# Prompt attention: the output product formed transposed, with values stationary and the exponentials moving as two fp32r parts

## What was changed

k, q and v are loaded by head (blocks of 64 columns) straight into the tiles with the extra columns, which takes GpSimd's copies away; q is scaled when it leaves PSUM. v is split into a high and a low fp32r part. ScalarE writes the exponentials a second time as the fp32r high part, GpSimd subtracts to get the low part, and "weigh" becomes three fp32r products per step (high v x high p, low v x high p, high v x low p), with v stationary and up to 512 queries moving. The result is transposed, 65 partitions x 512 queries; per group ScalarE copies it to SBUF and TensorE turns it back before VectorE divides.
The product now follows its score by four steps and not two, across the ends of heads, and the rings are six deep. The turns of the next head's k move from the third query group's last four steps on, one a step and with one PSUM bank (two before), those of q to every second step of the last group. In a turn VectorE takes over one of ScalarE's two copies.

```diff
--- before.py
+++ after.py
@@ -118,8 +118,11 @@
+        aug = HEAD_DIM + 3
+        self.k_first, self.q_first, self.v_first = overlay(
+            ("k_first", [P, 2, PROMPT_TILES, aug], F32), ("q_first", [P, 2, PROMPT_TILES, aug + 3], F32),
+            ("v_first", [P, 2, PROMPT_TILES, HEAD_DIM], F32))
+        self.kqv_loaded = [m.sems(x, 2) for x in ("k_first_loaded", "q_first_loaded", "v_first_loaded")]
...
-                for n, b in enumerate((Z_KA, Z_QA, Z_VA)):
-                    src = z[b, 0:SEQ, 0:P].rearrange("(t p) c -> p t c", p=P)
-                    sp.dma_start(arena.kqv[:, n], src).then_inc(arena.kqv_loaded[n], 16)
+                for h in range(2):
+                    for n, (b, dst) in enumerate(((Z_KA, arena.k_first), (Z_QA, arena.q_first), (Z_VA, arena.v_first))):
+                        src = z[b, 0:SEQ, h * HEAD_DIM:(h + 1) * HEAD_DIM].rearrange("(t p) c -> p t c", p=P)
+                        sp.dma_start(dst[:, h, :, 0:HEAD_DIM], src).then_inc(arena.kqv_loaded[n][h], 16)
...
-    LAG = 2
-    P_RING = 4
-    TURNS = 3 * GROUPS
+    LAG, BACK = 4, 2
+    P_RING = 6
+    TURNS = 2 * GROUPS
...
-        raw = (arena.kqv, m.sb("raw1", [P, 3, T, P]))
-        q_aug = m.sb("q_aug", [P, 2, T, AUG + 3])
-        k_aug = m.sb("k_aug", [P, 2, T, AUG])
-        v_aug = m.sb("v_aug", [P, 2, T, HEAD_DIM + 1])
+        own_k, own_q = m.sb("k_aug", [P, 2, T, AUG]), m.sb("q_aug", [P, 2, T, AUG + 3])
+        own_v = m.sb("v_raw", [P, 2, T, HEAD_DIM])
+        v_hi = m.sb("v_hi", [P, 2, T, HEAD_DIM + 1], F32R)
+        v_lo = m.sb("v_lo", [P, 2, T, HEAD_DIM], F32R)
...
+        p_hi = m.sb("p_hi", [P, P_RING, BLK], F32R)
+        p_lo = m.sb("p_lo", [P, P_RING, BLK], F32R)
+        o_sb = m.sb("o_sb", [P, 2, BLK])
...
+        def all_steps(do):
+
+            do.split(0)
+            do.decay(0)
+            for c in range(TURNS):
+                do.turn(0, c)
             for u in MAX_UNITS[0]:
-                do.maximum(h, hh, u)
-            do.negate(h, hh, 0)
-            do.turn(h, hh, 2 * GROUPS)
-
-        def head(do, h, hh, last=False):
-
-            for n, (g, j) in enumerate(FIN):
-                do.score(h, hh, n)
-                if hh == 0:
-                    do.past(h, g, j)
-                steps = QG * (g + 1)
-                if g < GROUPS - 1:
-                    per = 3 if g == 0 else 2
-                    units = MAX_UNITS[g + 1][per * j:per * (j + 1)]
-                    for u in units:
-                        do.maximum(h, hh, u)
-                    if units and units[-1] == MAX_UNITS[g + 1][-1]:
-                        do.negate(h, hh, g + 1)
-                elif not last:
-                    if j == 0:
-                        do.decay(h + 1, 1 - hh)
-                    if j < 2 * GROUPS:
-                        do.turn(h + 1, 1 - hh, j)
-                    elif j < 2 * GROUPS + QG:
-                        do.maximum(h + 1, 1 - hh, MAX_UNITS[0][j - 2 * GROUPS])
-                        if j == 2 * GROUPS + QG - 1:
-                            do.negate(h + 1, 1 - hh, 0)
-                if n >= LAG:
-                    do.weigh(h, hh, n - LAG)
-                if j == steps - 1 and (g < GROUPS - 1 or not last):
-                    following = (h, hh, 2 * GROUPS + g + 1) if g < GROUPS - 1 else (h + 1, 1 - hh, 2 * GROUPS)
-                    do.turn(*following)
-            for n in range(N_FIN - LAG, N_FIN):
-                do.weigh(h, hh, n)
-
-        def all_heads(do):
-
-            start(do, 0, 0)
-            for h in range(HEADS):
-                do.pair_begins(h // 2)
-                head(do, h, h % 2, last=(h == HEADS - 1))
+                do.maximum(0, u)
+            do.negate(0, 0)
+            do.turn_max(0, 0)
+            ends = {}
+            for s in range(STEPS + LAG + BACK):
+                h, n = divmod(s, N_FIN)
+                if s < STEPS:
+                    g, j = FIN[n]
+                    last = h == HEADS - 1
+                    do.score(s)
+                    if h % 2 == 0:
+                        do.past(h // 2, g, j)
+                    if g < GROUPS - 1:
+                        per = 3 if g == 0 else 2
+                        units = MAX_UNITS[g + 1][per * j:per * (j + 1)]
+                        for u in units:
+                            do.maximum(h, u)
+                        if units and units[-1] == MAX_UNITS[g + 1][-1]:
+                            do.negate(h, g + 1)
+                    if not last:
+                        if g == 1 and j == 4:
+                            do.split(h + 1)
+                        if g == 2 and j == 7:
+                            do.decay(h + 1)
+                        if g == 2 and j >= 8:
+                            do.turn(h + 1, j - 8)
+                        if g == 3 and j < 8 and j % 2 == 1:
+                            do.turn(h + 1, GROUPS + j // 2)
+                        if g == 3 and 9 <= j < 9 + QG:
+                            do.maximum(h + 1, MAX_UNITS[0][j - 9])
+                            if j == 8 + QG:
+                                do.negate(h + 1, 0)
+                if LAG <= s < STEPS + LAG:
+                    do.weigh(s - LAG)
+                if s < STEPS:
+                    if j == QG * (g + 1) - 1 and (g < GROUPS - 1 or not last):
+                        do.turn_max(*((h, g + 1) if g < GROUPS - 1 else (h + 1, 0)))
+                done = s - LAG - BACK
+                if done >= 0 and done % N_FIN + 1 in FIN_END:
+                    do.turn_back(done // N_FIN, FIN_END.index(done % N_FIN + 1))
...
+            class GpSimdPart(Part):
+                def split(self, h):
+                    pool.wait_ge(vhi_ready, h + 1)
+                    pool.tensor_tensor(v_lo[:, h % 2], v_of(h), v_hi[:, h % 2, :, 0:HEAD_DIM].bitcast(F32),
+                                       ALU.subtract).then_inc(vlo_ready, 1)
+                    if h == 0:
+                        gather(0)
+                        ones_of(own_k, own_q, filled)
+
+                def past(self, pair, g, j):
+                    if pair >= 1 and g == 0 and j == 0:
+                        gather(pair)
+
+                def weigh(self, s):
+                    _, w = width(*FIN[s % N_FIN])
+                    pool.wait_ge(phi_ready, s + 1)
+                    wait_from(pool, pv_done, s + 1 - P_RING)
+                    pool.tensor_tensor(p_lo[:, s % P_RING, 0:w], probs[:, s % P_RING, 0:w], p_hi[:, s % P_RING, 0:w].bitcast(F32),
+                                       ALU.subtract).then_inc(plo_ready, 1)
+
+            all_steps(GpSimdPart())
...
+            def high(s):
+                _, w = width(*FIN[s % N_FIN])
+                act.wait_ge(exp_done, s + 1)
+                wait_from(act, pv_done, s + 1 - P_RING)
+                act.copy(p_hi[:, s % P_RING, 0:w], probs[:, s % P_RING, 0:w]).then_inc(phi_ready, 1)
 
             class ScalarPart(Part):
-                def turn(self, h, hh, c):
+                def turn(self, h, c):
+                    hh, at = h % 2, slice((c % GROUPS) * BLK, (c % GROUPS + 1) * BLK)
+                    bank = c % 2 if h == 0 else 0
+                    if c == 0:
+                        act.wait_ge(padded, 2 * min(h + 1, 2))
+                        wait_from(act, st_done, (h - 1) * N_FIN)
                     act.wait_ge(turned, h * TURNS + (c + 1))
-                    at = slice((c % GROUPS) * BLK, (c % GROUPS + 1) * BLK)
                     if c < GROUPS:
-                        if c == 0 and h >= 2:
-                            act.wait_ge(pv_done, (h - 1) * N_FIN)
-                        if c == 0 and h == 1:
-                            act.wait_ge(padded, 4)
-                        act.copy(kA[0:AUG, hh, at], t_ps[0:AUG, c % 2, :]).then_inc(k_high, 1)
-                        act.copy(kB[HEAD_DIM:P, hh, at], t_ps[0:HEAD_DIM, c % 2, :]).then_inc(k_high, 1)
-                    elif c < 2 * GROUPS:
-                        act.copy(qA[0:AUG, hh, at], t_ps[0:AUG, c % 2, :]).then_inc(q_high, 1)
-                        act.copy(qB[0:HEAD_DIM, hh, at], t_ps[0:HEAD_DIM, c % 2, :]).then_inc(q_high, 1)
+                        act.copy(kA[0:AUG, hh, at], t_ps[0:AUG, bank, :]).then_inc(k_high, 1)
                     else:
-                        act.copy(qA[HEAD_DIM:AUG, hh, at], t_ps[HEAD_DIM:AUG, c % 2, :]).then_inc(max_set, 1)
-
-                def score(self, h, hh, n):
-                    _, w = width(*FIN[n])
-                    act.wait_ge(st_done, h * N_FIN + (n + 1))
-
-                    act.wait_ge(pv_done, h * N_FIN + max(n + 1 - P_RING, 0))
-                    act.activation(probs[:, n % P_RING, 0:w], st_ps[:, n % 2, 0:w], ACT.Exp).then_inc(exp_done, 1)
-
-            all_heads(ScalarPart())
+                        act.mul(qA[0:AUG, hh, at], t_ps[0:AUG, bank, :], HEAD_DIM ** -0.5).then_inc(q_high, 1)
+
+                def turn_max(self, h, g):
+                    at = slice(g * BLK, (g + 1) * BLK)
```

(224 more changed lines are left out.)

108 lines of the change are left out of this document (43 added, 65 removed).

## The computation

```python
def one_block(args):                      # 128 queries, all keys
    qi, fi, pi = args
    s = jnp.einsum('bqhd,bkhd->bhqk', qi, k) * dh ** -0.5
    s = s + fi.transpose(0, 2, 1)[..., :, None] - fk_t[..., None, :]   # cumulated log forget values
    s = jnp.where(k_pos[None, :] <= pi[:, None], s, -jnp.inf)
    p = jax.nn.softmax(s, axis=-1)
    return jnp.einsum('bhqk,bkhd->bqhd', p, v)
```

## Baseline

| | us |
|---|---|
| median of 3 runs | 3768.41 (3767.76 to 3774.6) |
| the profiled execution | 3772.22, span 3770.5 |
| first instruction of prompt attention | at 1791.73 of the span |
| first exponential | at 1815.0 |
| last write of its output tile | from 2381.02, for 0.42 |
| busy in 2033 to 2105 (72.00 us) | PE 69.04, PEld 58.62, DVE 31.12, ACT 32.46, POOL 5.78 |
| granted clock from 1888 to 2322 | 1.00 (0.77 in 1815 to 1888) |

### One profiled run, no edit

The page is one execution under the profiler, slowest core; times in us unless marked ns, Lnnn a source line. Parts: engine busy times, 40 slices in busy tenths (PEclk is TensorE's granted clock), DMA queues, the critical chain, the costliest instruction groups (busy, mean ns, idle before and its releaser), DMA issues. The chain is left out here.

```text
span 3770.5 us, 54826 instructions
## 1 busy us (share of the span) xinstructions
PE 3637.9 (96%) x19019; PEld 2944.3 (78%) x19019; DVE 1801.7 (48%) x3041; ACT 1681.4 (45%) x3417; POOL 1067.6 (28%) x754
## 2 busy tenths in 40 slices
PE   8999999999999999999899999899999999799999
PEld 6788888788878888887678878677777777588787
DVE  3134423332123543321545445588888888543432
ACT  4224423455223533543444544577777777311222
POOL 0011122320011132220110010377777777322200
PEclk9999999999999999999699999999999999899999
DMA  4233334333233334333311001599999999544422
GB/s 161 77 121 132 114 127 146 121 103 129 98 112 119 123 133 158 112 130 94 84 34 35 24 18 60 186 336 337 336 333 334 335 325 332 212 160 155 155 87 79
DMA packets 353783, 590.42 MB, mean 157 GB/s; under 512 B 44037, under 2 KB 89717, under 8 KB 353530
## 3 DMA queue, kind: packets, MB, share of 16 engines
q1 hardware_dynamic: 341378, 579.94, 44.9%
q10 hardware_dynamic: 11584, 5.13, 0.5%
q0 software_dynamic: 576, 2.10, 0.2%
HBM read 475.25 MB, written 111.83 MB: 156 GB/s over the span
## 5 line engine op out<-in xcount | busy, mean ns | idle before, releaser
L992 PE MATMUL prj_z_ps<-prj_w_hi,prj_h_hi 128*128 128x512 f32 x2312 | 924.0, 400 | 2.8 <-DVE prj_w_lo L788 2.8
L994 PE MATMUL prj_z_ps<-prj_w_hi,prj_h_lo 128*128 128x512 f32 x2312 | 902.5, 390 | 0.0
L993 PE MATMUL prj_z_ps<-prj_w_lo,prj_h_hi 128*128 128x512 f32 x2312 | 901.3, 390 | 0.0
L1800 POOL TENSOR_TENSOR sa_v_lo<-sa_v_raw,sa_v_hi 128x1024 fp32r<-128x1024 f32 x256 | 608.7, 2400 | 217.0 <-DVE sa_v_hi L1939 216.5
L994 PEld LDWEIGHTS prj_z_ps<-prj_w_hi,prj_h_lo 128*128 128x128 f32 x2312 | 434.3, 188 | 93.6
L992 PEld LDWEIGHTS prj_z_ps<-prj_w_hi,prj_h_hi 128*128 128x128 f32 x2312 | 435.3, 188 | 89.9 <-DVE prj_w_lo L788 5.5
L993 PEld LDWEIGHTS prj_z_ps<-prj_w_lo,prj_h_hi 128*128 128x128 f32 x2312 | 435.4, 188 | 84.8
L1933 DVE TENSOR_TENSOR sa_kT_lo<-sa_t_ps,sa_kT_hi 128x512 fp32r<-128x512 f32 x512 | 344.9, 685 | 136.7 <-ACT sa_kT_hi L1822 133.2
L1822 ACT CAST sa_kT_hi<-sa_t_ps 128x512 fp32r<-128x512 f32 x512 | 291.8, 590 | 125.9 <-PE sa_t_ps L2086 119.1
L2086 PE MATMUL sa_t_ps<-arena_ident,arena_k_raw 128*128 128x128 f32 x2048 | 301.4, 278 | 25.1 <-DVE sa_kT_lo L1933 18.4
L2086 PEld LDWEIGHTS sa_t_ps<-arena_ident,arena_k_raw 128*128 128x128 f32 x2048 | 242.3, 142 | 104.4 <-DVE sa_kT_lo L1933 34.0
(11 more groups left out here) (308 smaller groups left out, 5913.6 us busy)
## 6 DMA issues: line engine op xcount, KB each, us to landing
arena_k_raw<-in_cache_k_dram SPq DMA_DIRECT2D x512, 256.0 KB, 4.0
sa_v_raw<-in_cache_v_dram SPq DMA_DIRECT2D x512, 256.0 KB, 4.2
arena_w_raw<-in_w_main_dram SPq DMA_DIRECT2D x272, 256.0 KB, 4.1
z_scratch<-prj_z_sb SPq DMA_DIRECT2D x272, 256.0 KB
arena_mg<-z_scratch SPq DMA_DIRECT2D x51, 512.0 KB, 4.3
arena_cu<-extp_scratch SPq DMA_DIRECT2D x48, 256.0 KB
arena_x_in<-in_x_all_dram SPq DMA_DIRECT2D x17, 512.0 KB, 3.8
prj_aux<-z_scratch SPq DMA_DIRECT2D x34, 256.0 KB, 2.7
```

The costliest lines, as they stand in the source:

```text
L992: pe.matmul(out, h_hi[:, slot_of(t), k], hi, start=(k == 0), stop=False)
L993: pe.matmul(out, h_hi[:, slot_of(t), k], lo, start=False, stop=False)
L994: mm = pe.matmul(out, h_lo[:, slot_of(t), k], hi, start=False, stop=(k == KC - 1))
L1800: pool.tensor_tensor(v_lo[:, w % 2, at], v_raw[:, w % RING, at], v_hi[:, w % 2, at].bitcast(F32), ALU.subtract).then_inc(vlo_ready, 1)
```

## A guess before measuring

TensorE, busy 69 of 72 us, was taken to bound prompt attention; 73 - 14 - 8 - 7 = 44 us, plus one or two across the ends of heads, gave 3722 us, between 3692 and 3750.

## Timing with the edit

The edit cost 2.4% of the run time.

| | before | after |
|---|---|---|
| median, us | 3768.09 (4 runs) | 3863.19 (4 runs) |
| ratio to before | | 1.0243, 95% interval 1.0227 to 1.0258 |
| span of the profiled execution | 3770.5 | 3861.9 |
| last write of the output tile of prompt attention | from 2381.02 | from 2472.4 |

A forecast was written before the change was run, and what follows sets the result against it.

The forecast's parts named there:

- TensorE's stream bounds the stage: Prompt attention: TensorE is busy 69 of 72 us, so what its stream loses is the gain until another limit.
- the others "fit": Last group, steps without maximum units: TensorE needs 1.15 us, ScalarE near 1.2, GpSimd's subtraction 1.2; they fit but cap the gain.
- The turns of k: Next head's k, one bank: each turn waits some 3 us against some 2 of TensorE work; minus 7 us over seven heads.
- The way back of the result: Turning the result back: four transposes a group, 0.44 us by starts, under 2 us a head; minus 14 us.
- The gain of the product: Three fp32r products replace the fp32 one: full step from 1.88 to about 1.61 us, 9 us a head, 73 in eight.
- The rival that was named: GpSimd's subtraction, slowed beside VectorE, takes 2 us a step: 320 steps last 640 us, time 3842 us; slower had 0.05.
- the prediction's term of 8 us: Last query group: ScalarE and GpSimd cap the gain there, perhaps 1 us a head; minus 8 us.

## Afterwards

### Why the prediction was wrong

It said 3722 us, faster; the time was 3863 us, slower.

**That TensorE's stream bounds the stage, and that the others "fit": this step failed, and it is the main cause.** The prediction compared amounts of work (1.15 us of TensorE, 1.2 of ScalarE, 1.2 of GpSimd a step) and, but for the turns of k, had no term for the order in which each engine does them. The amounts were nearly right: the subtraction took 1.28 us on 512 columns (the median; 1.15 is the mean over all widths), and a full step ran at 1.15 us on TensorE where nothing stood in the way. But each engine works through its own stream in order. GpSimd's low part of the next head's v (the subtraction that makes it) was placed at the fifth step of the second query group in every engine's stream, in front of GpSimd's subtraction of the exponentials of four steps earlier, the very ones that TensorE wants next. There it waited for VectorE, which gets to that step only when TensorE has; so GpSimd, which should be ahead, stood idle for 7.84 us, the distance of four steps between score and product was used up, and TensorE stood for about 5 us in each of seven heads, with a granted clock of 0.50 (1.2 GHz) for some us. Moving this one operation later on GpSimd, with all work kept, brought the time from 3863 to 3821 us: 43 of the 95 us. In the traces it took 48 of the 90 us by which prompt attention had grown.

**The turns of k: right mechanism, wrong size.** A turn is four transposes that bring a quarter of the next head's k into place. The prediction saw that a single PSUM bank chains each turn to ScalarE's copy and two VectorE operations, and put it at 7 us. The trace has 2.81 us from one turn to the next, at successive steps of the third query group:

```profile
2119.20 0.65 PE L1571 MATMUL pa_t_ps<-arena_ident,pa_k_aug 128*67 128x128 f32 x4 [1.13 <-DVE pa_kB L1476]
...
2122.01 0.65 PE L1571 MATMUL pa_t_ps<-arena_ident,pa_k_aug 128*67 128x128 f32 x4 [1.16 <-DVE pa_kB L1476]
```

TensorE waited 24.6 us for VectorE's part of these turns. The third query group, into which the turns moved, grew by 43.9 us over seven heads; the last and the first group together, which the turns left, took only 8.4 us less. With the same turns at every second step the kernel took 3839 us, 25 us less.

**The way back of the result: its transposes were priced (14 us), its wait was not.** The prediction had 0.44 us of transposes a group, and they took 0.41. TensorE also waited 0.46 to 0.67 us at most of them, 13.7 us in all, for ScalarE's copy, which stands behind the exponential and the copy of that step. With the copy one step earlier the kernel took 3854 us, 9 us less; in the traces the stage was 12.1 us shorter.

**The gain of the product: mis-sized.** The 0.87 us of the fp32 product were read from a step in which the small bf16 product that masks the diagonal ran ahead of it. In a step without one it took 0.81, as here before:

```profile
2086.45 1.00 PE L1567 MATMUL pa_o_ps<-pa_v_aug,pa_probs 128*128 128x65 f32 x8
...
2087.26 0.48 PE L1549 MATMUL pa_st_ps<-pa_qA,pa_kA 128*128 128x512 f32 x1
```

The first score product after it took 0.31 against 0.23. Against 3 x 0.23 that is 0.81 + 0.08 - 0.69 = 0.20 us a full step. Behind a masking product the three fp32r products took 0.72, so there it is 0.87 + 0.08 - 0.72 = 0.23; neither is the 0.27 that was forecast. That makes 34 x 8 full steps worth 54 to 63 us and not 73, of which the turning back takes some 16: 0.41 us for each of 32 groups, and 0.08 for the score product behind it.

**The rival that was named was the wrong one.** GpSimd was suspected, but for its rate: 2 us a subtraction, 640 us for all. It took 362 us busy in all, with 1.28 us as the median on 512 columns, and GpSimd was idle before it for 230 us. The forecast of 3842 us for that case lies near the result by accident: with the same 320 subtractions the kernel ran in 3821 us once the low part of v was moved, and in 3789 us with all three waits mended.

With the three waits mended together the kernel took 3789 us, 1.0042 of the time before (1.0027 to 1.0056), and the stage 578.0 us against 567.4. So even then the fp32r product doesn't pay. TensorE's remaining waits in the stage are 70 us by their list, 22 before. The heads that also gather the cache's decay cost 7.0 us more than the others, where before it was 0.4; what each part of that costs was not tried by a run. The heads without the gather gained 0.9 us each (68.6 for 69.5), where the forecast comes to 5.5 a head. Nor was the prediction's term of 8 us for ScalarE and GpSimd as the limit in the last group.

### What to carry to other kernels

Where several engines walk through one common schedule, an operation of an engine that should run ahead must not be placed by the step of the engine that consumes it: ask of every item in its stream what it waits for and what stands behind it. A work balance that fits says only that no engine is full; compare group by group, and look at a head without the extra item (here the last one) to see what that item costs. And read a cost from a step with no unusual neighbour.

### What the hardware showed beside it

Short VectorE operations became long while GpSimd was at work. The copy of 8 columns in SBUF took 0.17 us before, with GpSimd idle:

```profile
1988.47 0.17 DVE L1445 COPY pa_whole<-pa_cum 128x8 f32<-128x8 f32 x1
```

With the three waits mended, beside GpSimd's subtraction for v:

```profile
1988.91 2.35 POOL L1384 TENSOR_TENSOR pa_v_lo<-pa_v_raw,pa_v_hi 128x1024 fp32r<-128x1024 f32 x1
...
1989.27 2.02 DVE L1507 COPY pa_whole<-pa_cum 128x8 f32<-128x8 f32 x1
```

It took 2.02 us and ended at 1991.29, GpSimd's operation at 1991.26. One of VectorE's subtractions of 1024 columns with both inputs in SBUF took 1.96 us in place of 1.22 when it started behind one of GpSimd's (2.20 with the copy of the result alone moved), and a subtraction of GpSimd's that started behind one of VectorE's took 1.98 in place of 1.28. VectorE's reductions out of PSUM kept their 0.68. The Trainium skill, SBUF — State Buffer, Who interferes with whom, calls the port pair that VectorE and GpSimd share an exclusive lock, which whoever comes first holds for its whole instruction. The copy, which ended with GpSimd's operation, agrees. It is one more reason why work given to GpSimd isn't free. With the copy of the result alone moved, each of heads 2, 4 and 6 had TensorE wait 1.0 us more behind the longer subtraction; how much of the 7.0 us of the gathering heads is due to it stays open.

The granted clock fell to 0.50 with each stop of 5 us and products started 0.43 us apart for a while, so a stop cost more than its length: the seven stops lasted 34.6 us, and without them the second query groups of these heads took 41.9 us less. By the Trainium skill, TensorE: Matmul & The Clock Gate, Part 1, there are two states, 1.2 and 2.4 GHz; the rows show these two.
